# Routing's gate table on one Trainium2 core: wide key comparisons, weighting on the pool engine, twelve more split columns

## The edit

VectorE makes the tile A of a group as it makes B, by one operation over 128x1024 that holds ones where the key equals e1, and signals it by a new semaphore `a_hot`. The pool engine multiplies the tile in place by the gates, repeated over the 128 keys, and signals `a_ready`, for which TensorE waits as before. The pool engine's stores are put between its multiplications: the store of run c stands behind the multiplication of group 4c + 4, the last one at the end. The twelve whole columns of this part leave the set `WHOLE` and become split; the sixteen whole columns of the earlier part stay.

```diff
     WHOLE = {first + n for first in (PART + 2, LAST[0] + 2) for n in range(16, 24)}
-    WHOLE |= {LAST[1] + 2 + n for n in range(FREE) if n % 5 in (0, 2, 4)}
...
+        a_hot = sem("a_hot")
...
             @block.gpsimd
             def _(pool):
-                for c in range(T // GATE_RUN):
+                def store(c):
                     pool.wait_ge(g_read, (c + 1) * RUN)
                     pool.dma_start(G[c], tiles[c % 2]).then_inc(stored[c % 2], 16)
+
+                pool.wait_ge(e_read, 2)
+                for g in range(GROUPS_):
+                    at = g * GATE_TOKENS
+                    pool.wait_ge(a_hot, g + 1)
+                    pool.tensor_tensor(A[:, g % 2], A[:, g % 2], gateT[:, at:at + GATE_TOKENS].unsqueeze(2).to_broadcast([P, GATE_TOKENS, P]), ALU.mult).then_inc(a_ready, 1)
+                    if g and g % RUN == 0:
+                        store(g // RUN - 1)
+                store(T // GATE_RUN - 1)
...
                     at = g * GATE_TOKENS
-                    for n in range(GATE_TOKENS):
-                        i = dve.tensor_scalar(A[:, g % 2, n], io[:], e1T[:, at + n:at + n + 1], gateT[:, at + n:at + n + 1], ALU.is_equal, ALU.mult)
-                    i.then_inc(a_ready, 1)
+                    dve.tensor_tensor(A[:, g % 2], io[:].unsqueeze(1).to_broadcast([P, GATE_TOKENS, P]),
+                                      e1T[:, at:at + GATE_TOKENS].unsqueeze(2).to_broadcast([P, GATE_TOKENS, P]), ALU.is_equal).then_inc(a_hot, 1)
                     dve.tensor_tensor(B[:, g % 2], io[:].unsqueeze(1).to_broadcast([P, GATE_TOKENS, P]),
                                       e2T[:, at:at + GATE_TOKENS].unsqueeze(2).to_broadcast([P, GATE_TOKENS, P]), ALU.is_equal).then_inc(b_ready, 1)
```

## What the kernel has to compute

```python
def block(hb):
    q = (hb @ wq).reshape(PEER_BLOCK, PEER_HEADS, 2, PEER_DKEY // 2)
    s = jnp.einsum('thsd,snd->thsn', q, subkeys).astype(jnp.float32)
    s1, i1 = lax.top_k(s[:, :, 0], PEER_TOPK)
    s2, i2 = lax.top_k(s[:, :, 1], PEER_TOPK)
    ...
    idx = e1 * PEER_KEYS + e2
    gate = jax.nn.softmax(sc, axis=-1).astype(hb.dtype)
    u_sel = u_tab[idx]
    v_sel = v_tab[idx]
    act = jax.nn.gelu(jnp.einsum('td,thkd->thk', hb, u_sel), approximate=False) * gate
    return jnp.einsum('thk,thkd->td', act, v_sel)
```

## The kernel as it stood

| | us |
|---|---|
| three runs | 3022.68, 3028.22, 3035.86 |
| profiled execution | 3024.86 |
| its span | 3023.1 |
| TensorE busy | 2832.3 (94%) |
| VectorE busy | 2212.1 (73%) |
| ScalarE busy | 1584.2 (52%) |
| pool engine busy | 148.1 (5%) |

### One profiled run, no edit

How to read it: one execution, slowest core, us unless ns; L and a number is a source line. 1 busy time by engine, 2 the same in 40 slices (tenths; PEclk the granted TensorE clock), 3 DMA queues, 4 the chain that set the end, 5 groups by cost and what they waited for, 6 DMA issues and landing times. The chain is left out here.

```text
span 3023.1 us, 47396 instructions
## 1 busy us (share of the span) xinstructions
PE 2832.3 (94%) x17356; PEld 2325.8 (77%) x17357; DVE 2212.1 (73%) x3315; ACT 1584.2 (52%) x1896; POOL 148.1 (5%) x77
## 2 busy tenths in 40 slices
PE   7999898999999999997879998889999999999997
PEld 3797546998978888886669986767787887778885
DVE  5675763889788767666755556669999555998897
ACT  4354303334633445446434445358778544887685
POOL 0000000000000000000000000001003100200002
PEclk9999899999999999999989999889999999999999
DMA  8570242554687666653134532169999865999996
GB/s 317 209 258 32 77 181 73 147 156 174 236 268 240 210 216 212 214 175 131 39 147 176 188 111 70 67 245 419 412 394 419 295 226 191 394 412 411 385 378 283
DMA packets 216120, 694.17 MB, mean 230 GB/s; under 512 B 22471, under 2 KB 58744, under 8 KB 213112
## 3 DMA queue, kind: packets, MB, share of 16 engines
q1 hardware_dynamic: 210264, 659.39, 59.6%
q0 software_dynamic: 5376, 31.98, 3.1%
q10 hardware_dynamic: 288, 0.26, 0.0%
HBM read 662.20 MB, written 29.36 MB: 229 GB/s over the span
## 5 line engine op out<-in xcount | busy, mean ns | idle before, releaser
L4254 DVE TENSOR_TENSOR moe_low<-moe_raw,moe_hi 128x2048 fp32r<-128x2048 f32 (+1 forms) x352 | 754.5, 2191 | 70.5 <-ACT moe_hi L3914 63.8
L3914 ACT ACTIVATE moe_hi<-moe_raw 128x2048 fp32r<-128x2048 f32 (+1 forms) x352 | 625.3, 1837 | 34.1 <-DMA moe_raw<-in_moe_w 31.1
L1974 PE MATMUL exp_pO<-exp_vh,exp_ah 128*128 128x512 f32 x512 | 200.2, 391 | 2.2 <-DVE exp_al L2067 2.2
L1974 PE MATMUL exp_pO<-exp_vh,exp_al 128*128 128x512 f32 x512 | 199.6, 390 | 0.0
L1974 PE MATMUL exp_pO<-exp_vl,exp_ah 128*128 128x512 f32 x512 | 199.2, 389 | 0.0
L3703 PE MATMUL moe_pB<-moe_hi,moe_hEh 128*128 128x512 f32 x448 | 183.6, 410 | 14.7 <-DVE moe_low L4254 11.5
L1997 ACT ACTIVATE exp_vh<-value_ring 128x1024 fp32r<-128x1024 f32 x128 | 134.4, 1052 | 103.3 <-PE exp_pO L1974 76.7
L3689 PE MATMUL moe_pB<-moe_hi,moe_hEh 128*128 128x512 f32 x448 | 177.8, 397 | 5.8 <-DVE moe_hEl L4269 3.7
L2056 DVE TENSOR_TENSOR exp_vl<-value_ring,exp_vh 128x1024 fp32r<-128x1024 f32 x128 | 156.3, 1221 | 30.6 <-ACT exp_vh L1997 28.5
L3703 PE MATMUL moe_pB<-moe_low,moe_hEh 128*128 128x512 f32 x448 | 177.2, 396 | 0.0
L3689 PE MATMUL moe_pB<-moe_hi,moe_hEl 128*128 128x512 f32 x448 | 174.7, 390 | 0.0
(11 more groups left out here) (898 smaller groups left out, 6970.1 us busy)
## 6 DMA issues: line engine op xcount, KB each, us to landing
moe_raw<-in_moe_w SPq DMA_DIRECT2D x672, 512.0 KB, 12.9
value_ring<-in_peer_v SPq DMA_DIRECT2D x128, 512.0 KB, 4.4
key_ring<-in_peer_u SPq DMA_DIRECT2D x64, 512.0 KB, 3.6
exp_us<-in_peer_u SPq DMA_DIRECT2D x64, 512.0 KB, 5.0
inp_w<-in_w_mod SPq DMA_DIRECT2D x48, 512.0 KB, 8.0
inp_w<-in_w_tiles SPq DMA_DIRECT2D x40, 512.0 KB, 6.8
gates<-route_big POOLq DMA_DIRECT2D x8, 2048.0 KB, 7.2
exp_gs<-gates SPq DMA_DIRECT2D x32, 512.0 KB, 5.7
```

The lines of the kernel that those rows point to most:

```text
L1974: m = pe.matmul(pO[:, a, h], w[:, j % RING, ts], x, start=False, stop=False, skip_group_check=True)
L3914: act.activation(hi[:, n % HIGH:n % HIGH + count_], raw[:, n % RING:n % RING + count_], ACT.Copy).then_inc(hi_ready, count_)
L4254: dve.tensor_tensor(low[:, n % RING:n % RING + count_], raw[:, n % RING:n % RING + count_], hi[:, n % HIGH:n % HIGH + count_], ALU.subtrac ...
```

## Timing with the edit

Slower: a run takes 1.1% more time than it did.

The changed kernel takes 3060.68 us (median of 4 runs, 3059.65 to 3063.18) against 3026.93 us of before in the same comparison: ratio 1.0106, 95% interval 1.009 to 1.0121, so 27 to 37 us slower. Its profiled execution has a span of 3057.9 us, 34.8 more than before.

What follows compares the result with a forecast made beforehand. TensorE bounds the gate-table stretch before; after, VectorE's 92.3 us and the pool's 56.3 add up, ending it 29.8 to 35.3 later. The middle, 33, on 3024.9 gives 3058, plus 3.4 is 3061; range 3038 to 3086.

Steps and rivals of the forecast that it cites:

- What bounds the kernel before: Gate table at the end of routing: TensorE ends the stretch with 121.1 us of work, VectorE close behind with 111.
- The multiplication's own time: Pool engine's 128x1024 weighting in the gate table: 1.90 us each, with ends of 1.67 and 2.36.
- The exclusion: Gate table: VectorE and pool operations reading two SBUF operands block each other; each multiplication holds the way 1.76 us.
- The sum: Gate table: VectorE's 92.3 us and the pool's 56.3 add up; whole forecast 33 us slower, between two orders of operations.
- The first of the two sums: Gate table: the pool gets in between each B and the next A; 148.6 us, stretch ends 29.8 us later.
- The second sum: Gate table: VectorE goes on whenever ready, then both multiplications run; 9.63 us a pair of groups, 35.3 us later.
- the middle of 33: Gate table: 33 us of loss, taken between the 29.8 and 35.3 us of the two orders of operations.
- The tail: TensorE's work behind the last multiplication of the gate table: one group and three columns, 10.7 us.
- The clock: Rival, 12%: TensorE's clock falls to 1.2 GHz in a third of the pairs; 18 us more, 3079, or 3090 with slower multiplication.
- The stores: Eight gate-table stores between the pool's multiplications: put at nothing, 8 us in all if a conversion precedes ScalarE's copy.
- ScalarE's conversions: Twelve more conversions for the split columns, 12.8 us on ScalarE: hidden, as it stays under 80% busy.

Runs made afterwards that it cites:

- splitting with VectorE relieved: Changed kernel with key numbers read from PSUM and gate-table stores one group later on the pool engine; 3022.11 us against 3028.72 of before, ratio 0.9975.
- the kernel with PSUM: Changed kernel with the row of key numbers copied once into PSUM, read there by both comparisons; 3027.85 us against 3031.92 of before, ratio 0.9989.
- the one that halves it: Changed kernel with the pool engine weighting only four of each group's eight tokens; 3033.89 us against 3031.92 of before, ratio 1.0012.

## Looking back

### Why the prediction was right, step by step

*What bounds the kernel before.* TensorE at 121.1 us of work with VectorE close behind: right. Splitting alone gave VectorE the lead (132.6 us), splitting with VectorE relieved gave 119.1 against 126.9.

*The multiplication's own time.* 1.90 us from the 128x768 row with the repeated operand; the kernel with PSUM shows 1.90 where nothing blocks it. The row of the in-place one would have given 2.36. The Trainium skill's GPSIMD Engine Reference, section 3.1, led to an estimate of 2.25; here the measurement is shorter, with one operand repeated along the row. The records of the changed kernel, 2.81, are not its cost: 0.8 to 0.9 us of them are waiting.

*The exclusion.* Right, and shown by the edit that takes it away and by the one that halves it. The hold was put at 1.76 us; it is 1.70. The Trainium skill's page SBUF — State Buffer, section Who interferes with whom, says that a VectorE instruction with two SBUF inputs contends with a GpSimd instruction that reads SBUF, and that one with at most one SBUF input, outside the two-port performance modes, does not. The traces agree on both: 1.70 us of waiting in the change, 1.90 and 1.21 us side by side with the key numbers in PSUM.

*The sum.* The first of the two sums held: the pool engine got in between each B and the next operation. 148.6 us were forecast to the end of the last multiplication, 146.6 are measured; with 1.70 in the term, 92.3 + 32 x 1.70 = 146.7. The second sum, VectorE going on as long as it has work, is not seen in any of the 32 groups, and VectorE never waited for a buffer (0.0 us in front of L1834), so its 35.3 us and the middle of 33 were wrong as a mechanism. The stretch lost 29.0 us against 29.8 by the first sum. That the medians lie 33.8 us apart, near the forecast's 33, is luck: some 5 us of it do not come from the stretch.

*The tail.* 10.7 us were put behind the last multiplication, 12.0 are measured. The last products did not start at 851.28 but at 852.60, 1.3 us later, behind a column that began at 849.27; from 852.60 to the copy at 863.27 it is the 10.7 us of the sum.

*The clock.* The rival was half seen: from 710 to 850 us TensorE, idle 3 to 4 of each 20 us, is granted 0.91 or 0.92 in five of seven windows, and some groups run for the most part at the lower level of 1.2 GHz, as the one in the timeline of TensorE, with a granted clock of 0.61 from 712.88 to 716.05:

```profile
712.88 3.17 PE L1657 MATMUL route_pg<-route_big 128*128 128x128 f32 x16 [1.90 <-POOL route_big L1608]
```

It cost little, since VectorE did not wait for those products: it is busy 20.00 of 20 us in each window from 710 to 850. The tail is the place where it was felt. The group at 846.23 ran at a granted clock of 0.58 and took 3.04 us to the next start instead of 1.75, the column behind it 3.33 instead of 2.95. Without these 1.7 us the column would have ended at 850.9, ahead of the last multiplication's end, so the lower clock accounts for the tail's 1.3 us (an estimate from these rows). The rival's own figure of 3090 does not follow from its rows: 3079 and the 15 us of the slower multiplication are 3094.

*The stores.* "Nothing" was right with the exclusion as cover, 7.0 us of waits on the pool engine that nobody felt. The cover gone, their place in the pool engine's order cost 5.5 us of the stretch, of the 8 that the prediction gave as the most. The last store goes out 5.7 us after the last multiplication instead of 4.3, still under TensorE's columns.

*ScalarE's conversions.* Hidden, as put: 11 to 13 of 20 us busy.

### What to carry to other kernels

Before work goes from VectorE to the pool engine, count for both what reads two SBUF operands in that stretch: in this kernel these added up, whatever each engine's share was. A trace shows it at the first place where the two have met, as one operation that is longer than its twin by just what is left of the other. The way out may be as small as one operand: a constant kept in PSUM let the comparisons and the multiplication run side by side, and turned 29 us of loss in the stretch into 5 of gain, and into 10 with the stores one group later.

### What had not been expected of the hardware

Who gets in is not settled by these rows. In the gate table the multiplication, asked for while B ran, came in at the end of B in every group (its 32 records are 2.73 to 2.82 us long), though VectorE's next operation was ready. In the last stage a one-element addition of the pool engine, asked for in the same way, stood 13.50 us through several such ends, and such waits are there after the change too (8 additions with a mean of 7.09 us). What tells the two apart was not tried.
